# Mixture-of-experts stage of the first block: chunks of 64 rows in side-by-side pairs, first chunks at fixed places

## The edit

Every expert gets a first chunk of 64 rows at a fixed place (expert e at row 64 e), and 16 overflow chunks of 64 rows follow, given by the router to experts with more than 64 rows. Two chunks form a step of 128 rows; on TensorE each of them multiplies with its own expert's weights, its 64 rows being the stationary columns and its result going to its own 64 partitions. There are 16 steps of first chunks and 8 of overflow chunks, one of the latter after every second of the former. Weights of an overflow chunk are loaded only if the router's flag says that it has rows. The first four chunks' weights are issued ahead of the norm. The hidden layer now lies with rows on partitions and is turned by two transposes before the down product. Gate and up weights are stored so that a partition reads eight neighbouring rows. The turns and their barriers are gone; the row arrays shrink from 5,120 to 3,072 rows.

```diff
@@ -34,7 +34,9 @@
 HID = 256
 PLE = 256
 
-NBLK = -(-((2 * S - N_EXPERTS) // P + N_EXPERTS) // 8) * 8
+ROWS = 64
+NOVER = -(-(2 * S // (ROWS + 1)) // 2) * 2
+NROWS = (N_EXPERTS + NOVER) * ROWS
 QKV1 = 6 * W_A
 MASKED = -3.0e38
...
@@ -951,23 +955,34 @@
         v.wait_ge(*own.at())
         v.tensor_tensor(MSK[:], OH[0][:], OH[1][:], ALU.add).then_inc(s.masked, 1)
         v.wait_ge(s.counted, 1)
-        v.tensor_scalar(CNT[:, 0, :], c.PS[NT][:, 0:N_EXPERTS], float(P - 1), None, ALU.add).then_inc(*own.up())
+        v.tensor_scalar(CNT[:, 0, :], c.PS[NT][:, 0:N_EXPERTS], float(ROWS - 1), None, ALU.add).then_inc(*own.up())
+        v.tensor_scalar(CNT[:, 4, :], c.iota[:, 0:N_EXPERTS], float(ROWS), None, ALU.mult).then_inc(*own.up())
         v.wait_ge(*own.at())
         v.tensor_copy(CI[:], CNT[:, 0, :]).then_inc(*own.up())
         v.wait_ge(*own.at())
-        v.tensor_scalar(CI[:], CI[:], 7, None, ALU.logical_shift_right).then_inc(*own.up())
-        v.wait_ge(*own.at())
...
+        v.tensor_scalar(CNT[:, 1, :], CNT[:, 0, :], 1.0, -1.0, ALU.max, ALU.add).then_inc(*own.up())
         v.wait_ge(*own.at())
...
+        v.tensor_scalar(CNT[:, 3, :], CNT[:, 3, :], float(ROWS), float((N_EXPERTS - 1) * ROWS), ALU.mult,
+                        ALU.add).then_inc(*own.up())
+        v.wait_ge(*own.at())
+        v.tensor_tensor(CNT[:, 5, :], CNT[:, 3, :], CNT[:, 4, :], ALU.subtract).then_inc(*own.up())
         for i in range(NT):
-            v.tensor_tensor(SLT[:, i, :], c.PS[i][:, 0:N_EXPERTS], CNT[:, 3, :], ALU.add).then_inc(*own.up())
+            v.tensor_scalar(OVER[:, i, :], c.PS[i][:, 0:N_EXPERTS], float(ROWS), None, ALU.is_ge).then_inc(*own.up())
+            v.tensor_tensor(SLT[:, i, :], c.PS[i][:, 0:N_EXPERTS], CNT[:, 4, :], ALU.add).then_inc(*own.up())
+        v.wait_ge(*own.at())
+        v.tensor_tensor(OVER[:], OVER[:], CNT[:, 5, :].unsqueeze(1).to_broadcast([P, NT, N_EXPERTS]),
+                        ALU.mult).then_inc(*own.up())
+        v.wait_ge(*own.at())
+        v.tensor_tensor(SLT[:], SLT[:], OVER[:], ALU.add).then_inc(*own.up())
...
+        v.tensor_scalar(BF[:, 1, :], IOB[:], CNT[:, 2, N_EXPERTS - 1:N_EXPERTS], None, ALU.is_lt).then_inc(*own.up())
...
-AHEAD = 4
-TURN = 2 * AHEAD
...
+class Experts:
+    SLOTS = 4
+    def __init__(self, c, st, R, xn, gain, XS, YS, A, layer):
+        self.c, self.R, self.xn, self.gain, self.XS, self.YS, self.layer = c, R, xn, gain, XS, YS, layer
+        self.WG = [w[:].rearrange("p a f -> p (a f)").rearrange("p (g i f) -> p g i f", g=2, f=HID) for w in c.W]
+        self.WD = [sb(c, st, "WD", [P, 2, D]) for _ in range(self.SLOTS)]
+        self.XB = [sb(c, st, "XB", [P, D]) for _ in range(3)]
+        self.XT = [sb(c, st, "XT", [P, ND, P]) for _ in range(2)]
+        self.SG, self.H, self.HB = (sb(c, st, n, [P, HID]) for n in ("SG", "H", "HB"))
+        self.YB = [sb(c, st, "YB", [P, D]) for _ in range(2)]
+        self.w = [A[n].rearrange("l e d f -> (l e d) f") for n in ("w_exp_gate", "w_exp_up", "w_exp_down")]
+        self.scattered = (layer + 1) * 2 * NT * 16
+        over = iter(range(N_EXPERTS, N_EXPERTS + NOVER, 2))
+        self.blocks = []
+        for e in range(0, N_EXPERTS, 2):
+            self.blocks.append(e)
+            if e % 4 == 2:
+                self.blocks.append(next(over))
+        self.n = len(self.blocks)
+    def index(self, j, i):
+        return bass.IndirectOffsetOnAxis(ap=self.R.dest[:, j, i:i + 1], axis=0)
+    def chunk(self, k):
+        return self.blocks[k // 2] + k % 2
+    def load_up(self, k):
+        c, sp, e, j = self.c, self.c.sp, self.chunk(k), k % self.SLOTS
+        kw = {}
+        if e >= N_EXPERTS:
+            o = e - N_EXPERTS
+            kw = dict(cond=sp.value_load(self.R.some[0:1, ds(o, 1)], min_val=0, max_val=1))
+            e = sp.value_load(self.R.expert[0:1, ds(o, 1)], min_val=0, max_val=N_EXPERTS - 1)
+        rows = ds(self.layer * (N_EXPERTS * D) + e * D, D)
+        for g in range(2):
+            sp.dma_start(self.WG[j][:, g, :, :], self.w[g][rows, :].rearrange("(p i) f -> p i f", i=ND),
+                         **kw).then_inc(*c.w_in[j].up())
+    def load_down(self, k):
+        c, sp, e, j = self.c, self.c.sp, self.chunk(k), k % self.SLOTS
+        kw = {}
+        if e >= N_EXPERTS:
+            o = e - N_EXPERTS
+            kw = dict(cond=sp.value_load(self.R.some[0:1, ds(o, 1)], min_val=0, max_val=1))
+            e = sp.value_load(self.R.expert[0:1, ds(o, 1)], min_val=0, max_val=N_EXPERTS - 1)
+        rows = ds(self.layer * (N_EXPERTS * HID) + e * HID, HID)
+        sp.dma_start(self.WD[j][:], self.w[2][rows, :].rearrange("(i p) f -> p i f", p=P), **kw).then_inc(*c.wd_in[j].up())
+    def load_rows(self, n):
+        self.c.sp.dma_start(self.XB[n % 3][:], self.XS[ds(self.blocks[n] * ROWS, P), :]).then_inc(*self.c.xb_in[n % 3].up())
+    def load_first(self):
+        for k in range(self.SLOTS):
+            self.load_up(k)
+            self.load_down(k)
+    def sync(self, s):
+        c, sp = self.c, self.c.sp
+        sp.wait_ge(c.scattered, self.scattered)
+        for n in range(3):
+            self.load_rows(n)
+        for n in range(self.n):
+            if n + 3 < self.n:
+                sp.wait_ge(s.turned, n + 1)
+                self.load_rows(n + 3)
+            if n + 2 < self.n:
+                sp.wait_ge(s.up_summed, n + 1)
+                for k in range(2 * n + 4, 2 * n + 6):
+                    self.load_up(k)
+                sp.wait_ge(s.down_summed, 2 * n + 2)
+                for k in range(2 * n + 4, 2 * n + 6):
+                    self.load_down(k)
+            sp.wait_ge(s.y_copied, 2 * n + 2)
+            sp.dma_start(self.YS[ds(self.blocks[n] * ROWS, P), :], self.YB[n % 2][:]).then_inc(s.y_stored[n % 2], 16)
+    def scatter_gp(self):
+        c, g = self.c, self.c.g
+        if self.layer == 0:
             g.wait_ge(c.zeroed, 16)
         for j in range(2):
             for i in range(NT):
+                g.indirect_dma_start(out=self.XS[:, :], out_offset=self.index(j, i), in_=self.xn[:, i, :],
                                      in_offset=None).then_inc(c.scattered, 16)
 
+    def turn_pe(self, s, n):
+        c, pe = self.c, self.c.pe
+        pe.wait_ge(*c.xb_in[n % 3].next())
+        if n:
+            pe.wait_ge(s.xt_made, 2 * n)
+        for i in range(ND):
+            t = pe.transpose(c.PS[i // 4][:, (i % 4) * P:(i % 4 + 1) * P], self.XB[n % 3][:, i:D:ND], c.ident[:])
         t.then_inc(s.turned, 1)
+    def up_pe(self, s, n):
+        c, pe = self.c, self.c.pe
+        js = [(2 * n + h) % self.SLOTS for h in range(2)]
+        for j in js:
+            pe.wait_ge(*c.w_in[j].next(2))
         pe.wait_ge(s.xt_made, 2 * n + 2)
         if n >= 2:
+            pe.wait_ge(s.hidden, n - 1)
+        for i in range(ND):
+            for h, j in enumerate(js):
+                t = pe.matmul(c.PS[2 + n % 2][h * ROWS:(h + 1) * ROWS, :], self.XT[n % 2][:, i, h * ROWS:(h + 1) * ROWS],
+                              self.WG[j][:, :, i, :], start=(i == 0), stop=(i == ND - 1))
         t.then_inc(s.up_summed, 1)
+    def hidden_pe(self, s, n):
+        c, pe = self.c, self.c.pe
         pe.wait_ge(s.hidden, n + 1)
+        if n:
+            pe.wait_ge(s.hb_made, n)
+        for q in range(2):
+            t = pe.transpose(c.PS[4][:, q * P:(q + 1) * P], self.H[:, q * P:(q + 1) * P], c.ident[:])
+        t.then_inc(s.h_turned, 1)
+    def down_pe(self, s, n):
+        c, pe = self.c, self.c.pe
+        js = [(2 * n + h) % self.SLOTS for h in range(2)]
+        for j in js:
+            pe.wait_ge(*c.wd_in[j].next())
+        pe.wait_ge(s.hb_made, n + 1)
+        if n:
+            pe.wait_ge(s.y_copied, 2 * n)
         for col in range(2):
             for q in range(2):
+                for h, j in enumerate(js):
+                    t = pe.matmul(c.PS[5 + col][h * ROWS:(h + 1) * ROWS, :],
+                                  self.HB[:, q * P + h * ROWS:q * P + (h + 1) * ROWS],
+                                  self.WD[j][:, q, col * BANK:(col + 1) * BANK], start=(q == 0), stop=(q == 1))
             t.then_inc(s.down_summed, 1)
+    def tensor(self, s):
+        self.turn_pe(s, 0)
+        for n in range(self.n):
+            if n + 1 < self.n:
+                self.turn_pe(s, n + 1)
+            self.up_pe(s, n)
+            if n:
+                self.down_pe(s, n - 1)
+            self.hidden_pe(s, n)
+        self.down_pe(s, self.n - 1)
+    def turn_vector(self, s, n):
+        c, v = self.c, self.c.v
         v.wait_ge(s.turned, n + 1)
         if n >= 2:
             v.wait_ge(s.up_summed, n - 1)
         for half in range(2):
+            gb = self.gain[:, half * 4:half * 4 + 4].unsqueeze(2).to_broadcast([P, 4, P])
+            v.tensor_tensor(self.XT[n % 2][:, half * 4:half * 4 + 4, :], c.PS[half][:].rearrange("p (d f) -> p d f", f=P),
                             gb, ALU.mult).then_inc(s.xt_made, 1)
+    def vector(self, s):
```

(181 more changed lines are left out.)

## What the kernel has to compute

```python
expert_id = (g_sel[:, None] * EXPERTS_PER_GROUP + top_i).reshape(-1)   # 1,024 assignments
counts = jnp.zeros((N_EXPERTS,), jnp.int32).at[expert_id].add(1)
...
def expert_block(args):
    xb, e = args
    hid = jax.nn.silu(xb @ w_gate[e]) * (xb @ w_up[e])
    return hid @ w_down[e]
...
ys = ys * slot_gate[:, None].astype(ys.dtype)
out = jax.ops.segment_sum(ys, slot_tok, num_segments=N + 1)[:N]
```

## Baseline

| | us |
| --- | --- |
| median of 3 runs (7826.17 to 7831.03) | 7829.19 |
| the profiled execution's own time | 7818.58 |
| its span | 7816.8 |
| its TensorE busy | 6108.1 (78%) |
| its VectorE busy | 2626.0 (34%) |
| layer 0: gain vector of the norm before the router issued, at | 767.86 |
| layer 0: first expert weights issued, at | 829.20 |
| layer 0: first block's rows turned on TensorE, at | 878.20 |
| layer 0: first result gathered, at | 1444.73 |

### Profiler output for the unedited kernel

How to read it: one execution, slowest core, us unless ns; L and a number is a source line. 1 busy time by engine, 2 the same in 40 slices (tenths; PEclk the granted TensorE clock), 3 DMA queues, 4 the chain that set the end, 5 groups by cost and what they waited for, 6 DMA issues and landing times. The chain is left out here.

```text
span 7816.8 us, 62455 instructions
## 1 busy us (share of the span) xinstructions
PE 6108.1 (78%) x24197; PEld 3810.3 (49%) x24197; DVE 2626.0 (34%) x5604; ACT 1241.6 (16%) x2410; POOL 570.7 (7%) x607
## 2 busy tenths in 40 slices
PE   6867687678675876698985777777778987899998
PEld 2333566433334764254534555555563555554443
DVE  0052111100521111100004555555551786544333
ACT  0042001100410111000002333332320113100000
POOL 0000000000000000000001111111110001212211
PEclk9978788888787988899996777777779998999999
DMA  6201677332017773522221000000003636897775
GB/s 217 71 25 65 239 278 278 140 108 68 19 66 269 279 271 115 192 78 94 73 83 32 19 19 19 19 19 16 6 18 112 134 99 195 246 258 255 283 279 202
DMA packets 625975, 1026.78 MB, mean 131 GB/s; under 512 B 59665, under 2 KB 412945, under 8 KB 619921
## 3 DMA queue, kind: packets, MB, share of 16 engines
q1 hardware_dynamic: 543232, 850.80, 33.2%
q0 software_dynamic: 41472, 151.01, 5.8%
q10 hardware_dynamic: 40976, 20.97, 0.9%
HBM read 845.47 MB, written 177.21 MB: 131 GB/s over the span
## 5 line engine op out<-in xcount | busy, mean ns | idle before, releaser
L291 PE MATMUL PS<-HT,W 128*128 128x512 f32 x1792 | 793.2, 603 | 95.2 <-PEq L107 95.2
L2580 PE MATMUL PS<-HT,UT 128*128 128x384 f32 x2048 | 681.9, 494 | 9.9 <-DVE UT L2712 9.9
L2612 PE MATMUL PS<-W,room 128*128 128x512 f32 x1536 | 661.1, 593 | 3.3 <-DVE room L2793 3.3
L1062 PE MATMUL PS<-XT,W 128*128 128x128 f32 x5120 | 596.2, 278 | 7.8 <-ACT YB L1108 7.8
L291 PEld LDWEIGHTS PS<-HT,W 128*128 128x128 f32 x1792 | 346.4, 194 | 523.2 <-issue 521.7
L1062 PEld LDWEIGHTS PS<-XT,W 128*128 128x128 f32 x5120 | 584.3, 194 | 22.9 <-issue 15.8
L2580 PEld LDWEIGHTS PS<-HT,UT 128*128 128x128 f32 x2048 | 395.9, 195 | 282.0 <-issue 16.5
L313 DVE COPY stage<-PS 128x512 f32<-128x512 f32 (+1 forms) x102 | 63.5, 623 | 1382.4 <-PE PS L291 949.6
L2612 PEld LDWEIGHTS PS<-W,room 128*128 128x128 f32 x1536 | 292.3, 190 | 371.9 <-issue 371.7
L288 PE MATMUL PS<-W,HT 128*128 128x512 f32 x896 | 392.9, 601 | 34.6 <-PEq L107 34.6
L1053 PE MATMUL PS<-ident,XB 128*128 128x128 f32 x640 | 98.6, 310 | 283.1 <-PEq L107 167.8
(11 more groups left out here) (468 smaller groups left out, 8893.2 us busy)
## 6 DMA issues: line engine op xcount, KB each, us to landing
W<-in_w_in SPq DMA_DIRECT2D x42, 2048.0 KB, 8.6
W<-in_w_exp_gate SPq DMA_DIRECT2D x80, 1024.0 KB, 6.6
W<-in_w_exp_up SPq DMA_DIRECT2D x80, 1024.0 KB, 9.3
WD<-in_w_exp_down SPq DMA_DIRECT2D x80, 1024.0 KB, 11.2
W<-in_expert_u SPq DMA_DIRECT2D x512, 128.0 KB, 8.7
W<-in_expert_v SPq DMA_DIRECT2D x32, 2048.0 KB, 9.0
XB<-XS SPq DMA_DIRECT2D x80, 512.0 KB, 10.1
YS<-YB SPq DMA_DIRECT2D x80, 512.0 KB, 9.8
```

Source lines behind the costliest of these rows:

```text
L291: t = pe.matmul(ps, c.W[n][:, d, m * P:(m + 1) * P], h[:, d, 0:width], start=(d == 0), stop=(d == ND - 1))
L1062: t = pe.matmul(c.PS[4 * k + 2][:, m * P:(m + 1) * P], c.W[j][:, d, m * P:(m + 1) * P], XT[k][:, d, :], start=(d == 0), stop=(d == ND - 1))
L2580: t = pe.matmul(c.PS[e % 2][:, 0:self.DENSE], self.UT[e % self.AHEAD][:, d, :], c.HT[:, d, P:S], start=(d == 0), stop=(d == ND - 1))
L2612: t = pe.matmul(c.PS[2 * tt + col][:], self.GE[n % 3][:, q, (tt - 1) * P:tt * P], self.V[n % 2][:, q, col * BANK:(col + 1) * BANK], start= ...
```

## Timing with the edit

The edit saved 4.5% of the run time.

The changed kernel took 7475.48 us (median of 4 runs, 7470.05 to 7479.49) beside 7828.24 us before: a ratio of 0.9549, 95% interval 0.9532 to 0.9565, or 353 us less. Its profiled execution has a span of 7477.8 us, 339.0 us shorter than the one of before (which was itself some 10 us quicker than the median).

A forecast was written before the change was run, and what follows sets the result against it. TensorE was taken as the old bound, transfers close behind; afterwards the two alternate. Two layers each gain 567 less 410 us, less 2 x 5 plus 5, about 300 us: 7,530 us, range 7,430 to 7,650.

The forecast's parts named there:

- That the halves overlap: Expert stage on TensorE: the two 64-row halves' up passes overlap, 7.2 us a step instead of 14.3 us in turn.
- The pace of the loop: Expert loop of each layer: 24 steps at 17 us, 410 us, where the 40 old blocks take about 567 us.
- TensorE's work: Each expert step: 7.2 us up, 3.6 us down, about 3 us transposes and waits; 14 us, 336 us in all.
- the alternation: Expert loop: transfers and TensorE limit alternately, as every third step has almost nothing to load; 17 us a step expected.
- The transfer rate: Expert steps that load: 6.3 MB of weights and 1.05 MB of rows take 20.6 us at 356 GB/s.
- filled overflow chunks: Expert loop's transfers: a few overflow chunks with rows cost 10 to 30 us.
- The gain from dropping the turns: Old expert loop: after each turn's store wait and barrier, 20.27 us of idle TensorE, with rows queued behind weights.
- The early loads: Before the norm: 12.6 MB delays it some 36 us, about what the rows' wait behind weights gives back; little won.
- The smaller zero fill: Zero fill, now smaller: saves perhaps 5 us.
- The slower case: Expert loop: halves in turn and TensorE at 0.50 clock through weight waits; over 30 us a step, some 7,950 us; 0.04.

## Afterwards

### Why the prediction was right

The forecast was 7,530 us in a range of 7,430 to 7,650; 7475.5 us was measured. Below, the loop of a layer is the time from the first turning of rows to the first gather; a step is two chunks of 64 rows, and up and down are its two products on TensorE.

**The main cause.** Nearly all of the 353 us was gained in the loops of the two layers (173.2 and 169.4 us), and two things carry it. One is that the loop of a layer is no longer cut into five turns, each ending in a wait for stores and a barrier. With only that done to the kernel before, it took 7631.1 us, 194 us less. The other is that the new loop's 64-row halves overlap on TensorE. With the up product's overlap alone taken away, the changed kernel took 7634.7 us, the same as the old blocks in one turn (loops of 472.2 and 471.2 us). So chunks of 64 rows, 24 steps instead of 40 blocks and less traffic together brought nothing beyond that until two passes of the up product could run at a time; with this overlap they brought the other 156 us.

Two limits of this account should be kept in mind. In the run without overlap in up the down product still overlapped: 3.65 us a step instead of the 7.2 us that its 16 passes need one by one at 0.447 us. By an estimate from these numbers, losing that too would add some 85 us to a loop of 472 us and bring it nearly back to the 567 us that it took before the change. And the overlap would not have brought the 156 us on the old traffic: with the old blocks in one turn the transfers already ran at a share of 1.02 while TensorE was busy all the time. The overlap and the lighter traffic pay only together, and no run has the overlap with the old traffic.

**That the halves overlap** was read from eight passes of the attention on two 64-row halves of the contraction, which took 2.92 us where four of them alone would need 3.6 us. It held for halves of the output too: a pass cost 0.22 us instead of 0.447, up took 7.09 us (7.2 forecast) and down 3.60 us (3.6).

**The pace of the loop** was put at 17 us a step, with transfers and TensorE limiting in turn, 410 us for a layer. It took 393.3 and 400.6 us, 16.4 to 16.7 us a step. The 17 us were a judgement between 14 us of TensorE's work and 20.6 us of transfers, not a sum. The overflow steps ran without a wait, and of the others most waited 4 to 7 us for weights (14 in layer 0), as the alternation had it. Several terms inside were off, and partly made up for each other. TensorE's work was put at 14 us a step; a step without a wait took 11.7 us. Against that, nothing was put down for the slower clock behind each wait, which cost some 28 us in layer 0. The transfer rate was too low: 356 GB/s, measured on pieces of 1 KB, where the changed kernel reads gate and up weights in 8 KB pieces and reached about 400 to 419 GB/s at full share; with 1 KB pieces put back it took 7537.3 us, 62 us more, which is very near the forecast. And 10 to 30 us for filled overflow chunks were not needed: none had a row. Loading the empty chunks too made it 7553.0 us, 78 us more. So the closeness of the total is partly luck; the alternation of the two limits, on which it rests, is what the trace shows.

**The gain from dropping the turns** was not priced by itself; it stood inside the 567 us. It was there to be read: on average 20.7 us of idle TensorE at each of four restarts in a layer, and behind it passes at the lower clock, 23.8 us each. The prediction took the idle for rows queued behind weights. In the trace it is the last store of the turn: issued 9.7 us after TensorE had stopped, behind a block's weights, it took another 9.7 us to land, and the barrier came under 1 us later.

**The early loads** were forecast to win little, since they stand ahead of the norm's gain vector in the queue: right. With the loads issued after the router again the norm started 30.9 us earlier (36 forecast) and TensorE waited 52.2 instead of 25.6 us for its first rows; the kernel took 7476.7 us, the same.

**The smaller zero fill** was put at 5 us and is not visible: the expert stage of layer 0 begins 1.2 us earlier (766.68 against 767.86 us).

**The slower case** needed halves that run in turn and a clock that stays at its lower level through waits for weights. The up product in turn gave 7634.7 us, still faster than before by 190 us, with a granted clock of 0.98 over the loop and 10.2 us of waits for weights in it. In the changed kernel, with 72.9 us of such waits, the clock was at 0.50 only for some 4 us behind a wait (0.88 over the loop). So the two conditions did not come together. The price of this case was wrong too: 30 us a step instead of the loop's 567 us makes 153 us more a layer, some 8,140 us, not 7,950.

### What to carry to other kernels

Before pricing a new tiling, price the cuts in the old loop: a wait for stores with a barrier every eighth block cost 23.8 us each time. Taking it out of the old kernel, a change of two lines, brought 194 us, over half of what the rewrite brought. Look also at what such a wait really waits for: here it was the last store, standing in the queue behind weights for later blocks. Fewer rows a chunk paid on TensorE here only because two chunks run side by side. With that, waits for transfers appear, and what they carry starts to count: the empty chunks would have cost 78 us, the short pieces 62 us. A load issued "early" into a queue can be early only for itself: the small transfer that stood behind it in the same queue, here a gain vector, let the norm start 30.9 us later.

### What the runs showed of the hardware

- The length of contiguous pieces changed the rate at a full DMA share: 419 GB/s (28 us window, share 1.01) with gate and up weights in 8 KB pieces, 352 GB/s (31 us, share 1.06) with 1 KB pieces, the down weights' 4 KB pieces being the same in both. The Trainium skill's page "DMA: Bandwidth & Descriptors" (Specifications) gives 512 B as the smallest transfer for line rate; here 1 KB pieces did not reach the rate of 8 KB pieces.
- TensorE started passes out of the program's order when they used other output partitions: in the run with the halves' passes one after the other, a down pass of the first half began at 977.96 us, before up passes issued ahead of it, at 978.38 to 979.24 us. The Trainium skill's page "TensorE: Matmul & The Clock Gate" (Part 3, The mechanism) says that matmuls start strictly in order; this trace shows otherwise. So putting passes in another order in the program did not tell what the overlap is worth; it took passes that write all 128 output partitions (13.9 us for 32 of them, 0.43 us each).
- Waits of 5 us for weights cost more than themselves: the next up product took 8.5 to 9.7 us instead of 7.09, with a granted clock of 0.50 in its first 2 us and 0.88 over the loop. With the old blocks in one turn, without such waits, the granted clock over the loop was 0.99.
- At a restart of the kernel before, a 0.5 MB store issued behind 3 MB of weights landed 9.7 us after its issue (1100.61 to 1110.31 us), and the barrier behind it let TensorE go on 0.8 us later.
